# Products that follow norms and splits block by block, the last norm's squares summed while H is finished, and rwkv fills that alternate between array halves

### What is the reference?

```python
def rms_norm(x, g):
    y = x * lax.rsqrt(jnp.mean(x * x, axis=-1, keepdims=True) + RMS_EPS)
    return y * g

def rwkv_step(S, inp):
    r_t, w_t, k_t, v_t, kk_t, a_t = inp
    sa = jnp.einsum('bhvk,bhk->bhv', S, kk_t)
    S = (S * w_t[:, :, None, :] - sa[..., None] * (kk_t * a_t)[:, :, None, :]
         + v_t[..., None] * k_t[:, :, None, :])
    return S, jnp.einsum('bhvk,bhk->bhv', S, r_t)
...
def layer_forward(x, ...):
    xn = rms_norm(x, norm1_g)
    q, k, v, p_rw, gate_sb, gate_rw = jnp.split(xn @ w_in, IN_SPLITS, axis=-1)
    o_sb = sb_attention(q, k, v)                    # stick-breaking attention, 8 heads
    o_rw, wkv_new, shift_new = rwkv7_branch(p_rw, ...)   # 16 heads of 64
    mixed = sigmoid(gate_sb) * (o_sb @ w_branch_sb) + sigmoid(gate_rw) * (o_rw @ w_branch_rw)
    h = x + mixed @ w_out
    h = h + peer_ffn(rms_norm(h, norm2_g), ...)     # scores, top 16 keys, 16384 experts u and v
    return h, k, v, wkv_new, shift_new
...
y = rms_norm(h, final_norm_g)
```

### What was edited?

With the two norms n1 and n2, TensorE now stands in the norm's own stage and multiplies each block of the first unit (n2: two units, of `u`) as soon as that block is split; VectorE takes all low parts, GpSimd none, and n1's first weights are loaded and split during the squares. Attention and rwkv wait for their constants after their first products. In mix the first product follows the split block by block, and the first unit of the output projection is multiplied at the end of mix. `TAIL` goes from 22 to 26 units, so four more units of `u` are multiplied ahead of the experts, and of 44 expert groups with gathered rows 42 are left; every fourth of them takes one row more. The stage before the experts no longer waits for its stores at its end; the experts wait for them where they are read. The squares of the last norm are taken and added up on ScalarE, VectorE and GpSimd while the last blocks of H are added, and two sums (even, odd) go through TensorE. In rwkv the output fills and state fills of a pair take products for rows 0 to 63 and 64 to 127 of the array in turn, one bank taking both heads' diagonal places and the next the others; VectorE empties each bank with four instructions on 64 partitions in place of two on 128.

```diff
-        counts = {"attention": 4 * HEADS, "rwkv": 6 * PAIRS + 2, "mix": KB, "out": KB, "retrieval": 2 * PH + TAIL, "gates": 2 * GB_N}
+        counts = {"attention": 4 * HEADS, "rwkv": 6 * PAIRS + 2, "mix": KB, "out": KB, "n2": 2, "retrieval": 2 * PH + TAIL - 2, "gates": 2 * GB_N}
...
-                     ahead=[A["w_in"][0], A["w_in"][8]])
+                     ahead=[A["w_in"][0], A["w_in"][8]], then=lambda pe: unit_product(pe, W, 0, acc[0], xh, xl))
...
-            rows = mix(nc, S, A, W.phase(base["mix"]), [A["w_out"][0], A["w_out"][1]], acc, psS, psR, hh, hl, gates_d, o_d, u_d, rows)
+            rows = mix(nc, S, A, W.phase(base["mix"]), [A["w_out"][0], A["w_out"][1]], acc, psS, psR, hh, hl, gates_d, o_d, u_d, rows,
+                       lambda pe: unit_product(pe, W.phase(base["out"]), 0, acc[0], hh, hl))
             with ExitStack() as ctx2:
                 X = ctx2.enter_context(nc.sbuf_tensor("X2", [P, KB, T], F32))
-                out_projection(nc, S, A, W.phase(base["out"]), [A["w_q"][0], A["w_q"][1]], acc, psS, hh, hl, X, u_d, rows)
-                norm(nc, S, "n2", A, par, eps, psS, X, C_N2, hi=hh, lo=hl, keep=load_h)
+                out_projection(nc, S, A, W.phase(base["out"]), [A["u"][0], A["u"][1]], acc, psS, hh, hl, X, u_d, rows)
+                W2 = W.phase(base["n2"])
+
+                def two_units(pe):
+                    for c in range(2):
+                        yield from dense_product(pe, W2, c, acc[c][:, 0, 0:TD], hh, hl)
+                norm(nc, S, "n2", A, par, eps, psS, X, C_N2, hi=hh, lo=hl, keep=load_h, summed=True, W=W2, then=two_units,
+                     following=[A["w_q"][0], A["w_q"][1]])
...
+            norm(nc, S, "nf", A, par, eps, psS, H, C_NF, out=O["yT"], summed=True)
...
+                    if q == 2:
+                        W.load(sp, ahead[0], 0)
             if tag == "n1":
                 sp.dma_start(par[:, :], A["par"]).then_inc(sem("par"), 16)
-            for c, unit in enumerate(ahead):
-                W.load(sp, unit, c)
+                W.load(sp, ahead[1], 1)
             if keep is not None:
                 for q in range(4):
                     sp.dma_start(keep(4 * q, 4 * q + 4), X[:, 4 * q:4 * q + 4, :]).then_inc(sem("kept"), 16)
+                for c, unit in enumerate(following):
+                    W.load(sp, unit, c + 2)
                 sp.wait_ge(sem("kept"), 64)
...
-            for k in range(0 if keep is not None else KB):
+            for k in range(0 if summed else KB):
...
+                if ahead and k == 11:
+                    W.split_hi(act, 0)
+            if not summed:
                 act.wait_ge(sem("summed"), KB)
             act.wait_ge(sem("set"), 3 if tag == "n1" else 1)
             act.activation(RS[:, :].rearrange("p (h t) -> p h t", h=2), ps[:, :, 0:H2], ACT.Sqrt,
                            bias=eps[:, 0:1], scale=1.0 / D).then_inc(sem("square"), 1)
-            for c in range(len(ahead)):
-                W.split_hi(act, c)
+            if ahead:
+                W.split_hi(act, 1)
...
-            if hi is not None:
-                for k in range(1, KB, 2):
-                    pool.wait_ge(sem("scaled"), k + 2)
-                    split_lo(pool, k)
+            if following:
+                W.split_lo(pool, 2)
...
+            if then is not None:
+                steps = then(pe)
+                for k in range(KB):
+                    pe.wait_ge(sem("lo"), k + 1)
+                    mm = next(steps)
+                mm.then_inc(W.used, 2)
+                for mm in steps:
+                    pass
+                if following:
+                    mm.then_inc(W.used, 2)
...
-                if hi is not None and k >= 2 and k % 2 == 0:
+                if hi is not None and k >= 2:
                     dve.wait_ge(sem("scaled"), k)
-                    split_lo(dve, k - 2)
+                    dve.wait_ge(sem("hi"), k - 1)
+                    dve.tensor_tensor(lo[:, k - 2, :], XT[:, (k - 2) % 4, :], hi[:, k - 2, :].bitcast(F32),
+                                      ALU.subtract).then_inc(sem("lo"), 1)
...
+            def head(i, first):
                 def project(u):
                     pe.wait_ge(S["at_acc_free"], UNITS * i + u + 1)
                     for mm in unit_product(pe, W, u, acc[u % 2], xh, xl, UNITS, i):
                         pass
                     mm.then_inc(W.used, 2)
-                for u in range(3):
+                for u in range(1 if first else 0, 3):
                     project(u)
+                if first:
+                    pe.wait_ge(S["at_cst"], 64)
+                    pe.wait_ge(S["pad_set"], 1)
...
-            pe.wait_ge(S["rw_cst"], 64)
-            pe.wait_ge(S["rw_set"], 9)
 
             def project(c, per, i):
                 pe.wait_ge(S["rw_acc_free"], per * i + c + 1)
...
                     pass
             run(project(0, 0, 0))
             run(project(1, 0, 0))
+            pe.wait_ge(S["rw_cst"], 64)
+            pe.wait_ge(S["rw_set"], 9)
...
-                for q in range(2):
-                    slot(p + 5 + q, p + 3)
+                def places(n, x, t):
+
+                    for hh in range(2):
+                        q = x ^ hh
+                        yield bank(n)[rows(hh), t * CH:(t + 1) * CH], bank(n)[rows(hh), 256 + t * CH:256 + (t + 1) * CH], rows(q), 4 * hh + t, q
+                for x in range(2):
+                    slot(p + 5 + x, p + 3)
                     pass_waits()
-                    o, s = bank(p + 5 + q), rows(q)
-                    for hh in range(2):
-                        for t in range(4):
-                            j, r = 4 * hh + t, rows(hh)
-                            one(o[r, t * CH:(t + 1) * CH], NT[s, j, 0:CH], LTR[s, j, 1, :])
-                            one(o[r, 256 + t * CH:256 + (t + 1) * CH], NT[s, j, CH:P], LTR[s, j, 1, :], stop=False)
-                            mm = one(o[r, 256 + t * CH:256 + (t + 1) * CH], token_major(j, q, 3), MTR[s, j, 1, :], start=False)
+                    for t in range(4):
+                        for o, _, s, j, q in places(p + 5 + x, x, t):
+                            one(o, NT[s, j, 0:CH], LTR[s, j, 1, :])
+                        for _, o, s, j, q in places(p + 5 + x, x, t):
+                            one(o, NT[s, j, CH:P], LTR[s, j, 1, :], stop=False)
+                        for _, o, s, j, q in places(p + 5 + x, x, t):
+                            mm = one(o, token_major(j, q, 3), MTR[s, j, 1, :], start=False)
                     filled(mm)
-                for q in range(2):
-                    slot(p + 7 + q)
+                for x in range(2):
+                    slot(p + 7 + x)
                     pass_waits()
-                    o, s = bank(p + 7 + q), rows(q)
-                    for hh in range(2):
-                        for t in range(4):
-                            j, r = 4 * hh + t, rows(hh)
-                            one(o[r, t * CH:(t + 1) * CH], NT[s, j, 0:CH], token_major(j, q, 1))
-                            one(o[r, 256 + t * CH:256 + (t + 1) * CH], token_major(j, q, 2), token_major(j, q, 3), stop=False)
-                            mm = one(o[r, 256 + t * CH:256 + (t + 1) * CH], token_major(j, q, 1), NT[s, j, CH:P], start=False)
+                    for t in range(4):
+                        for o, _, s, j, q in places(p + 7 + x, x, t):
+                            one(o, NT[s, j, 0:CH], token_major(j, q, 1))
+                        for _, o, s, j, q in places(p + 7 + x, x, t):
+                            one(o, token_major(j, q, 2), token_major(j, q, 3), stop=False)
+                        for _, o, s, j, q in places(p + 7 + x, x, t):
+                            mm = one(o, token_major(j, q, 1), NT[s, j, CH:P], start=False)
                     filled(mm)
                 slot(p + 9, p + 4)
                 pass_waits()
...
                     read(dve.tensor_scalar(NT[:, j:j + n, :], slots(ps[:, 0:n * P], n), -1.0, None, ALU.mult))
 
                 chunks = lambda t, q: t.rearrange("p (t q n) -> p t q n", q=2, n=CH)[:, :, q, :]
-                for q in range(2):
-                    ps = ready(p + 5 + q)
-                    o = chunks(AR[:, 1, 0:SEQ], q)
-                    rs(dve.tensor_tensor(o, o, slots(ps[:, 0:256], 4), ALU.add), wait=False)
-                    read(dve.tensor_copy(chunks(AR[:, 0, 0:SEQ], q), slots(ps[:, 256:512], 4)))
-                for q in range(2):
-                    ps = ready(p + 7 + q)
-                    rs(dve.tensor_tensor(DI[:, q:8:2, :], slots(ps[:, 0:256], 4), over(eye, 4), ALU.add), wait=False)
-                    end = PP[:, (q + 1) * CH - 1:SEQ:2 * CH]
-                    read(dve.tensor_tensor(K0[:, q:8:2, :], slots(ps[:, 256:512], 4),
-                                           end.unsqueeze(2).to_broadcast([P, 4, CH]), ALU.mult))
+                for x in range(2):
+                    ps = ready(p + 5 + x)
+                    for hh in range(2):
```

(170 more changed lines are left out.)

11 lines of the change are left out of this document (2 added, 9 removed).

### What did one profiled run look like?

The page is one execution under the profiler, slowest core; times in us unless marked ns, Lnnn a source line. Parts: engine busy times, 40 slices in busy tenths (PEclk is TensorE's granted clock), DMA queues, the critical chain, the costliest instruction groups (busy, mean ns, idle before and its releaser), DMA issues. The chain is left out here.

```text
span 4964.2 us, 90896 instructions
## 1 busy us (share of the span) xinstructions
PE 4705.5 (95%) x35388; PEld 4529.8 (91%) x35388; DVE 2917.7 (59%) x4666; ACT 1411.4 (28%) x1816; POOL 2253.0 (45%) x878
## 2 busy tenths in 40 slices
PE   6999889999999799969999989999999999999998
PEld 5999888888989798969998989999999999999997
DVE  4333245555554433338778946647777777777775
ACT  3323322222222221122333333322333323323322
POOL 2222222212221133334442245547777777777773
PEclk8999999999999999989999999989999999999999
DMA  6999833333333277943234465548788888887883
GB/s 225 337 343 333 313 111 131 122 129 131 121 123 123 73 239 255 338 161 110 103 117 157 188 231 156 162 156 304 288 304 296 293 303 290 297 302 287 304 297 124
DMA packets 343105, 1077.01 MB, mean 217 GB/s; under 512 B 99328, under 2 KB 152960, under 8 KB 263808
## 3 DMA queue, kind: packets, MB, share of 16 engines
q1 hardware_dynamic: 291120, 782.96, 45.7%
q0 software_dynamic: 36864, 268.45, 14.5%
q10 hardware_dynamic: 14928, 22.84, 1.2%
HBM read 876.84 MB, written 197.29 MB: 216 GB/s over the span
## 5 line engine op out<-in xcount | busy, mean ns | idle before, releaser
L154 POOL TENSOR_TENSOR wlo<-raw,whi 128x2048 fp32r<-128x2048 f32 x170 | 785.9, 4623 | 2037.6 <-ACT whi L150 1778.5
L168 POOL TENSOR_TENSOR wlo<-raw,whi 128x1024 fp32r<-128x1024 f32 x432 | 1042.8, 2414 | 505.4 <-ACT whi L164 502.4
L164 ACT ACTIVATE whi<-raw 128x1024 fp32r<-128x1024 f32 x432 | 458.0, 1060 | 1042.8 <-PE psS L236 409.9
L236 PE MATMUL accs<-xh,whi 128*128 128x272 f32 x2624 | 575.1, 300 | 77.4 <-DMA at_before<-in_cst 40.5
L2151 DVE SCALAR_TENSOR_TENSOR Y<-R,HD,Y 128x2048 f32<-128x2048 f32 x127 | 461.3, 3632 | 218.6 <-DMA R<-in_v,IDX 213.1
L236 PE MATMUL accs<-xh,wlo 128*128 128x272 f32 x2624 | 544.8, 289 | 0.0
L236 PE MATMUL accs<-xl,whi 128*128 128x272 f32 x2624 | 544.1, 289 | 0.0
L236 PEld LDWEIGHTS accs<-xh,whi 128*128 128x128 f32 x2624 | 414.0, 189 | 101.4 <-issue 58.1
L236 PE MATMUL psS<-hh,wlo 128*128 128x416 f32 x1408 | 497.5, 353 | 0.0
L236 PE MATMUL psS<-hh,whi 128*128 128x416 f32 x1408 | 493.9, 351 | 0.0
L236 PE MATMUL psS<-hl,whi 128*128 128x416 f32 x1408 | 492.0, 349 | 0.0
(11 more groups left out here) (397 smaller groups left out, 9703.2 us busy)
## 6 DMA issues: line engine op xcount, KB each, us to landing
raw<-in_u SPq DMA_DIRECT2D x128, 1024.0 KB, 5.0
raw<-in_v SPq DMA_DIRECT2D x128, 1024.0 KB, 5.8
raw<-in_w_in SPq DMA_DIRECT2D x82, 1024.0 KB, 8.1
at_UI<-in_u SPq DMA_DIRECT2D x64, 1024.0 KB, 9.0
u_d<-at_UO SPq DMA_DIRECT2D x256, 256.0 KB, 6.2
g_d<-STG SPq DMA_DIRECT2D x8, 3328.0 KB, 10.3
Ge<-g_d SPq DMA_DIRECT2D x64, 416.0 KB, 8.4
wo_UI<-in_u SPq DMA_DIRECT2D x24, 1024.0 KB, 9.1
```

The lines of the kernel that those rows point to most:

```text
L154: pool.tensor_tensor(self.lo[:, c % 2, :], self.raw[:, c % 2, :], self.hi[:, c % 2, :].bitcast(F32), ALU.subtract).then_inc(self.split_don ...
L164: act.activation(self.half(self.hi, c, h), self.half(self.raw, c, h), ACT.Copy).then_inc(self.hi_done, 1)
L168: pool.tensor_tensor(self.half(self.lo, c, h), self.half(self.raw, c, h), self.half(self.hi, c, h).bitcast(F32), ALU.subtract).then_inc(se ...
L236: mm = pe.matmul(out, w(k), x(k, n), start=a, stop=z)
```

### How fast was the old version?

| what | before |
|---|---|
| median of three runs | 4964.0 us (4960.96 to 4967.25) |
| profiled execution | 4965.98 us, span 4964.2 us |
| TensorE matmul busy | 4705.5 us (95%) |
| VectorE / ScalarE / GpSimd busy | 2917.7 / 1411.4 / 2253.0 us |
| mean granted TensorE clock | 0.977 of full |
| granted clock in the first 62 us | 0.72 of full |
| TensorE's one wait at the first rwkv product (constants by DMA) | 8.0 us |
| TensorE's one wait at the first expert product | 11.0 us |

### What did the forecast say?

The prediction took TensorE, busy for 4705.5 of 4964.2 us, as the bound. It summed 15 + 15 + 6 + 8 + 12 + 24 + 12 - 4 = 88 us gained, giving 4876 us, between 4850 and 4908 us.

### Did it help?

Change in run time: -0.49%.

The changed kernel takes 4939.47 us (median of six runs, 4937.85 to 4949.63), the kernel before 4965.84 us beside it (six runs): a ratio of 0.9951, 95% interval 0.9941 to 0.9962. That is 26 us gained where 88 us were forecast, and the time lies above the stated range (4850 to 4908 us). The profiled execution took 4939.68 us, its span is 4937.8 us, its mean granted clock 0.978. In the 40 slices of the profile before, TensorE's busy share is 6 tenths in the first slice and in the one that holds n2, and 7 in one other.

A forecast was written before the change was run, and what follows sets the result against it.

The forecast's parts named there:

- seams between stages: TensorE's idle time where one stage follows another; credited with 52 us net of the cost in the experts.
- n1: First norm: TensorE idles 40.5 us during scaling and splitting; 96 products (12 us) move under it; 15 us gain.
- n2: Norm before retrieval: TensorE idles 40.6 us; a unit of 48 products (9 us) moves under it; 15 us gain.
- mix: Start of mix: TensorE waits 21.3 us for the first splits; 6 us gain.
- output projection: Between mix and the output projection TensorE waits 10.6 us; 8 us gain.
- openings: Start of rwkv and of the experts: 12 of the 19 us of waits there gained.
- fills: Rwkv output and state fills: 192 instructions take 6.7 us instead of 9.8; 3 us a pair, 24 us for eight.
- end: Last norm: the 13.66 us sum of squares and 2 us more ahead give way to short sums; 12 us gained.
- experts: Experts stage: gathers become slightly denser at 8 to 9 tenths of DMA; some 4 us cost.
- strongest counter-case: Experts: gathers and weight loads fall behind in 42 groups, TensorE waits over 2.5 us in each; all 88 us lost, 4980 us.

### Why was the prediction wrong?

**Main cause.** The forecast credited the seams between stages with TensorE's idle time, 52 us net of the cost in the experts, and the chip gave nothing net for them. With the rwkv fills alone the kernel took 4939.86 us, against 4966.71 us before and 4939.47 us for the whole change: the fills alone are worth the whole measured gain. In the traces the rwkv stage and the end give 29.1 us, and all other stretches together cost 2.6 us. The largest single loss is in the output projection: put back as it was, with all else changed, the kernel took 4924.65 us, 15 us less. Forecast and found by traces, in us: n1 15 and 4.3, n2 15 and 6.1, mix 6 and -0.6, output projection 8 and -13.3, openings 12 and 6.6, fills 24 and 18.9, end 12 and 10.2, experts -4 and -5.7.

**The step that failed: that a unit moved under an idle stretch saves its length.** The sum took "8 for the output projection" and "15 for n1". The product did move: unit 0 of the output projection began right behind the last product of mix, where it had begun 12.2 us later. But TensorE then outran its weights. The stage begins with 8.6 MB of loads, which take some 24.5 us in either kernel; the weights of unit 2 are the last of them, and their split takes 6.8 us more. SyncE issues these loads only when all engines have left mix, so the moved unit even puts them off: they start 12.3 us after the last product of mix in place of 9.7 us. Two units of 12.4 us used to cover them and now one does, so TensorE waits 15.4 us, and unit 2 begins 43.6 us after the last product of mix in place of 41.2 us. With only that unit put back it was 41.0 us, the wait 1.1 us. The stage with its first unit went from 224.7 to 238.0 us, and to 234.1 us with the unit put back; the time of that kernel (4945.25 us, a spread of 16 us) was no shorter, so what the unit costs the whole kernel is not settled. With the weights issued ahead of the other loads the kernel took 4940.57 us, no gain: the wait moved, to 4.0 us ahead of unit 2 and 8.8 us two units on.

**What the sum left out: VectorE's order.** In the output projection VectorE also turns (transposes) rows that the experts need later, and the change has it turn them after the addition and not ahead of it. SyncE stores those rows and loads more of them between two loads of weights, so a later turn makes the weights late: three waits of 2.7 us in mid-stage, and the next norm starts 10.9 us after TensorE's last sum in place of 5.6 us. With that order alone put back the kernel took 4931.51 us, 8 us less, the three waits were gone, and the two stretches together took 13.0 us less. The prediction doesn't mention this part of the change.

**n1: 15 us forecast, 4.3 us found.** The first attention unit now ends with the norm, and the load of unit 2, issued at 58.2 us behind constants and rows, is landed at 68.6 us. TensorE waits 7.6 us for its split, and comes back at half its clock. Stretches of the changed kernel (its us, PE busy, PEld, DVE, ACT, POOL, granted clock, DMA share, GB/s):

```profile
55.50:67.70 12.20, 12.20 (x96) 12.04 (x96) 3.96 (x2) 1.91 (x2) 0.00 (x0) 1.00 0.87 313
67.80:75.30 7.50, 0.00 (x0) 0.01 (x1) 0.56 (x1) 2.42 (x2) 4.50 (x1) 0.72 0.89 295
75.30:81.30 6.00, 5.98 (x26) 6.00 (x27) 2.31 (x1) 0.00 (x0) 0.00 (x0) 0.50 1.05 401
```

At full clock 96 matmuls take 12.2 us; the 26 in the 6.0 us behind the wait would take 3.3, so the wait costs 2.7 us more than it lasts. A second wait in the first head grew from 1.9 to 7.7 us. The attention stage was not altered in an experiment, so that its loads are the cause rests on the trace. The gain itself is small against the spread: the same stretch took 125.5 to 131.4 us in the five kernels that hold the changed n1, and 130.9 to 132.0 us in the three with the old one.

**n2: 15 us forecast, 6.1 us found.** Most of the missing time is the late start of the norm told above: with the output projection as before, this stretch takes 45.2 us, of which 16.6 are the two moved units, and gains 12 us.

**mix: 6 us forecast, none found.** The wait ahead of it shrank by 7.2 us, but mix itself took 7.8 us more: 1.9 us of waits for low parts, 3.3 us of wait for the low part of a unit's weights, and more matmuls at half clock, 6.2 us of them at its start in place of 3.6 us and 3.4 us behind that second wait. Mix was not put back by itself; it took 202.7 to 203.5 us in the five kernels that hold the new one, and 195.5 to 198.0 us in the three with the old.

**Fills: 24 us forecast, right.** Alone they gave 27 us, a pair 129.7 instead of 132.8 us, with the four fills down from 10.0 to 6.5 us on TensorE. VectorE is the next limit: emptying them takes it 6.1 us in place of 3.0, and it ends 1.6 us after TensorE's last product of them; TensorE also waits 0.49 us for it now between the second and third fill. The Trainium skill, page TensorEngine Tiling (Array Packing), section Performance Considerations, says that tiling speeds up TensorE and not the emptying of PSUM; the trace agrees, as one copy out of PSUM takes VectorE 0.41 us now and 0.42 us before. In the changed kernel the rwkv stretch gained only 18.9 us. That is no chance of one trace: it took 1081.0 to 1084.0 us in the five kernels with all the new norms and mix, and 1076.2 and 1077.5 us in the two that have the fills without them. Two falls of the clock, about 2 us each (last section), are part of it; its pairs without such a fall take 130.0 to 130.6 us in place of 129.6 to 130.1 us, and why stays open.

**The openings of rwkv and the experts: 12 us forecast, 6.6 us found.** The waits fell by 8.0 us (from 8.0 to 3.7 and from 11.0 to 7.3 us), the two stretches that hold them by 6.6 us. Right in kind, some half in size: the profile puts none of the 11.0 us that are left down to a transfer, but to the engines' own change of stage.

**The end: 12 us forecast, 10.2 us found.** Right by the stretch; with the fills and the end alone the kernel took 4934.9 us, only 5 to 6 us better than with the fills alone.

**The experts: 4 us of cost forecast, 5.7 us found.** The wait for the first addition to H grew from 6.2 to 9.1 us and those for the coefficients (`clo`) from 2.0 to 6.1 us. The gathers did not fall behind in every group, as the forecast's strongest counter-case had it: TensorE waits 15.5 us in the whole stage, against 8.1.

### What carries over to other kernels?

Idle time of TensorE at a seam is worth its length only if what comes next is there too: before a product is pulled ahead, look up when the weights of the unit after it land, and what is queued in front of them. Where one engine issues stores and loads in order, the order of two instructions on VectorE can set when weights arrive. And take a bundle of changes apart: here one part was worth the whole gain, one cost 15 us, and the sum looked like a small success.

### What did the runs show of the hardware that was not expected?

- VectorE takes as long on 64 partitions as on 128: the copy of 256 columns out of PSUM took 0.42 us before, on 128 partitions, and 0.41 us after, on 64. Twice as many instructions on half the partitions took its work for the four fills of a pair from 3.0 to 6.1 us.

```profile
1016.06 0.42 DVE L1222 COPY AR<-psR 128x256 f32<-128x256 f32 x1
```

```profile
879.74 0.41 DVE L1229 COPY AR<-psR 64x256 f32<-64x256 f32 x1
```

- The granted clock fell to half for 3.4 us twice in the rwkv stage of the changed kernel (from 1139.4 and 1402.3 us), while TensorE was busy throughout. In the 3.4 us ahead of each fall TensorE had stood for just under 1 us, in a wait for VectorE of 0.8 to 1.0 us that ends the fills of every pair, and most pairs have no fall. Three pairs in a row (stretch, its us, PE busy, PEld, DVE, ACT, POOL, granted clock, DMA share, GB/s) show what it costs; the third has the dip:

```profile
824.25:954.56 130.31, 124.33 (x1650) 115.53 (x1648) 71.28 (x116) 31.14 (x41) 27.82 (x7) 1.00 0.37 125
954.56:1084.55 129.99, 124.30 (x1650) 115.50 (x1648) 71.41 (x116) 31.15 (x41) 27.80 (x7) 1.00 0.37 125
1084.55:1216.64 132.09, 125.89 (x1650) 116.78 (x1646) 71.28 (x116) 31.14 (x41) 27.82 (x7) 0.99 0.37 123
```

  The same 1,650 matmuls take 2.1 us more. The kernel before has one such fall too, near the end of its rwkv stage:

```profile
1690.00:1693.40 3.40, 3.40 (x18) 2.78 (x19) 0.74 (x4) 0.00 (x0) 0.00 (x0) 0.50 0.02 5
```

  With the fills alone there is none; the other five kernels that were tried have one or two each, at another time in nearly each. What sets them off was not found.
- VectorE's scaling of a block in n1 was slowed by GpSimd taking every other low part beside it. Timelines of VectorE, of the kernel before (x2: two blocks in one line) and then of the changed one:

```profile
43.85 0.71 DVE L358 TENSOR_TENSOR xl<-n1XT,xh 128x544 fp32r<-128x544 f32 x1
44.49 2.54 DVE L400 SCALAR_TENSOR_TENSOR n1XT<-X,par,n1RS 128x544 f32<-128x544 f32 x2
46.95 0.71 DVE L358 TENSOR_TENSOR xl<-n1XT,xh 128x544 fp32r<-128x544 f32 x1
```

```profile
43.57 0.71 DVE L422 TENSOR_TENSOR xl<-n1XT,xh 128x544 fp32r<-128x544 f32 x1
44.21 0.77 DVE L417 SCALAR_TENSOR_TENSOR n1XT<-X,par,n1RS 128x544 f32<-128x544 f32 x1
44.90 0.71 DVE L422 TENSOR_TENSOR xl<-n1XT,xh 128x544 fp32r<-128x544 f32 x1
```

  Of the two blocks in one line of the kernel before, the one that VectorE starts while GpSimd subtracts takes 1.85 us and the next 0.77 us, as long as with GpSimd idle. Norm n2 of the same kernel shows the slow one apart:

```profile
2168.07 1.68 POOL L358 TENSOR_TENSOR hl<-n2XT,hh 128x544 fp32r<-128x544 f32 x1 [8.27 <-DVE n2XT L400]
```

```profile
2168.48 1.85 DVE L400 SCALAR_TENSOR_TENSOR n2XT<-X,par,n2RS 128x544 f32<-128x544 f32 x1
```

  Two blocks took 3.1 us with GpSimd's help (43.85 to 46.95), and VectorE alone takes 1.33 us for each (43.57 to 44.90), 2.7 us for two: the help cost more than it took over.
